# Expert 0's down projection: from plain fp32 matmuls to split weights in three passes

## What was changed

Expert 0's down units are no longer in `WHOLE`, the set of units that are used raw. So ScalarE and VectorE split them too, they take places in the ring of `hi` and `lo`, and their raw buffers are freed by VectorE's subtraction and not by TensorE. Expert 0's hidden units are split into `hT_hi` and `hT_lo` like the others', with one more VectorE subtraction behind expert 1's `lo` units. The turns already split whatever isn't in `WHOLE`, so the four units are split there, ahead of expert 2's first three. The order of TensorE's work stays.

```diff
-WHOLE = {n for l in (0, 1) for n in [gu0(l, 0) + k for k in range(GU)] + [dn0(l, 0) + k for k in range(DN)]}
+WHOLE = {gu0(l, 0) + k for l in (0, 1) for k in range(GU)}
...
-        h0 = place("h0", [P, KF, P], F32, 28 * KB)
...
                 silu(0)
-                act.wait_ge(hT_ready, m0 + 1)
-                copy(h0[:, :, 0:T], slots(ps[:, 4:5, :])).then_inc(hT_hi_ready, 1)
+                h_hi(0)
                 turn(0)
...
                 for k in range(4, GU):
                     own_lo(gu0(layer, 1) + k)
+                h_lo(0)
                 route_gates(layer)
                 turn(0, gates=True)
...
-                    if c == 1:
-                        pe.wait_ge(hT_hi_ready, m0 + 1)
-                    elif c + m0:
-                        pe.wait_ge(hT_lo_ready, plus(c + (E - 1) * layer - (c > 0), i))
+                    if c + m0:
+                        pe.wait_ge(hT_lo_ready, plus(c + m0, i))
...
                 def down(c, step=0, i=0, units=range(DN), bank=2, parts=(hT_hi, hT_lo)):
-                    pe.wait_ge(hT_lo_ready, plus(c + (E - 1) * layer, i))
+                    pe.wait_ge(hT_lo_ready, plus(c + m0 + 1, i))
...
-                def down_first():
-
-                    pe.wait_ge(hT_hi_ready, m0 + 1)
-                    if m0:
-                        pe.wait_ge(y_copied, m0)
-                    for k in range(DN):
-                        n = dn0(layer, 0) + k
-                        wait_raw(pe, n)
-                        for h in range(2):
-                            ins = nc.tensor.matmul(ps[0:T, 2 + h, :], h0[:, k, 0:T], flat(raw_units(n))[:, h * BANK:(h + 1) * BANK],
-                                                   start=(k == 0), stop=(k == DN - 1))
-                        ins.then_inc(unit_used, 1)
-
                 gate_up_first()
                 turn_h(0)
                 gate_up(1)
                 gates_to_slots(layer)
                 turn_x(2)
-                down_first()
+                down(0)
                 turn_h(1)
```

More of the change, by code:

```diff
@@ L625, in overflow_dve @@
                 with dve.If(load > T * turn):
-                    dve.wait_ge(hT_lo_ready, (E - 1) * (layer + 1))
+                    dve.wait_ge(hT_lo_ready, E * (layer + 1))
                     dve.wait_ge(gates_done, layer + 1)
@@ L714, in overflow_pe @@
                     pe.wait_ge(y_copied, E * (layer + 1))
-                    pe.wait_ge(hT_lo_ready, (E - 1) * (layer + 1))
+                    pe.wait_ge(hT_lo_ready, E * (layer + 1))
                     expert(turn, 0)
```

## What the kernel has to compute

```python
def grouped_moe(x, router_w, router_bias, w_gate, w_up, w_down):
    ...
    gates = jnp.einsum('tk,tke->te', w, jax.nn.one_hot(expert_idx, N_EXPERTS, dtype=jnp.float32)).astype(x.dtype)
    y = jnp.zeros_like(xt)
    for e in range(N_EXPERTS):
        h = jax.nn.silu(xt @ w_gate[e]) * (xt @ w_up[e])
        y = y + gates[:, e:e + 1] * (h @ w_down[e])
    return y.reshape(bn, s, d)
```

## The kernel as it stood

| what | value |
|---|---|
| time, median of 3 runs | 1177.28 us (1177.07 to 1179.39) |
| time of the profiled execution | 1176.74 us |
| its span in the trace | 1175.1 us |
| TensorE matmul (PE) busy | 1085.5 us, 92% |
| VectorE (DVE) busy | 823.3 us, 70% |
| ScalarE (ACT) busy | 632.5 us, 54% |
| chain that ended last, by engine | PE 90%, DVE 6%, DMA 2% |
| mean granted TensorE clock | 0.97 |

### Profiler output for the unedited kernel

One profiled execution on the slowest core, in us unless ns is written; L12 is line 12 of the kernel. 1 busy time (PEld: TensorE's weight loads), 2 busy tenths in 40 slices (PEclk: granted clock), 3 DMA queues, 4 the chain that ended last, 5 costly groups with the idle time before them and its releaser, 6 DMA issues.

```text
span 1175.1 us, 15133 instructions
## 1 busy us (share of the span) xinstructions
PE 1085.5 (92%) x5326; PEld 854.7 (73%) x5326; DVE 823.3 (70%) x1010; ACT 632.5 (54%) x743; POOL 90.4 (8%) x93
## 2 busy tenths in 40 slices
PE   6999999899999999928999999999899999999950
PEld 5888888467777777717887888888657777777740
DVE  5454466688898898966516455436778899989947
ACT  5322333358888888842417332223347888888831
POOL 1000000101111110000000000000101111111102
PEclk9999999999999999968999999999999999999985
DMA  9234323689999999963304222421569999999933
GB/s 343 72 105 183 143 90 123 193 334 400 399 380 382 390 378 390 391 241 159 147 15 179 72 77 103 177 74 54 210 258 391 400 399 382 378 390 382 386 126 134
DMA packets 50014, 288.80 MB, mean 246 GB/s; under 512 B 9096, under 2 KB 9256, under 8 KB 20384
## 3 DMA queue, kind: packets, MB, share of 16 engines
q1 hardware_dynamic: 36960, 255.87, 56.5%
q0 software_dynamic: 8112, 16.77, 4.1%
q10 hardware_dynamic: 4880, 15.32, 3.6%
HBM read 277.07 MB, written 23.07 MB: 255 GB/s over the span
## 4 chain that ended last, share of the span: by engine, by line
PE 90%; DVE 6%; DMA 2%; ACT 1%; issue 1%; SPq 0%; ACTq 0%; DVEq 0%
PE ps L469 27%; PE ps L471 27%; PE ps L470 26%; PE ps L1765 2%; DVE hot L501 1%; DMA Y<-y_rows 1%; PE ps L1923 1%; PE ps L1671 1%; PE ps L1823 1%; PE ps L1841 1%; PE ps L1790 1%; PE ps L1689 1%; DVE stats L1239 1%; DVE lo L465 1%; PE ps L1660 1%; DVE X L1247 1%
## 5 line engine op out<-in xcount | busy, mean ns | idle before, releaser
L465 DVE TENSOR_TENSOR lo<-raw,hi 128x1024 fp32r<-128x1024 f32 x312 | 366.7, 1219 | 94.2 <-ACT hi L454 92.5
L454 ACT ACTIVATE hi<-raw 128x1024 fp32r<-128x1024 f32 x312 | 314.8, 1055 | 136.0 <-PE ps L471 80.2
L469 PE MATMUL ps<-hi,xgT_hi 128*112 128x512 f32 x480 | 189.9, 396 | 0.0
L471 PE MATMUL ps<-hi,xgT_lo 128*112 128x512 f32 x480 | 188.7, 393 | 0.0
L470 PE MATMUL ps<-lo,xgT_hi 128*112 128x512 f32 x480 | 187.3, 390 | 0.0
L465 DVE TENSOR_TENSOR lo<-raw_more,hi 128x1024 fp32r<-128x1024 f32 x128 | 153.3, 1220 | 35.5 <-ACT hi L454 33.9
L454 ACT ACTIVATE hi<-raw_more 128x1024 fp32r<-128x1024 f32 x128 | 132.1, 1056 | 68.1 <-DMA raw_more<-in_w_moe 49.0
L469 PE MATMUL ps<-xT_hi,hi 128*128 128x512 f32 x320 | 127.4, 398 | 10.5 <-DVE lo L465 8.9
L470 PE MATMUL ps<-xT_lo,hi 128*128 128x512 f32 x320 | 125.3, 392 | 0.0
L471 PE MATMUL ps<-xT_hi,lo 128*128 128x512 f32 x320 | 125.1, 391 | 0.0
L471 PEld LDWEIGHTS ps<-hi,xgT_lo 128*112 128x112 f32 x480 | 83.8, 175 | 26.1
(11 more groups left out here) (192 smaller groups left out, 1426.6 us busy)
## 6 DMA issues: line engine op xcount, KB each, us to landing
raw<-in_w_moe SPq DMA_DIRECT2D x128, 1024.0 KB, 13.0
raw_more<-in_w_moe SPq DMA_DIRECT2D x64, 1024.0 KB, 12.5
raw<-in_w_dense SPq DMA_DIRECT2D x39, 1024.0 KB, 5.0
Y<-y_rows SPq DMA_DIRECT2D x16, 512.0 KB, 7.0
x_rows<-X ACTq DMA_DIRECT2D x8, 512.0 KB, 2.6
xT_raw<-in_x_t SPq DMA_DIRECT2D x4, 512.0 KB, 6.3
X<-in_x SPq DMA_DIRECT2D x1, 2048.0 KB, 10.0
mix_par<-in_ln_par ACTq DMA_DIRECT2D x4, 512.0 KB, 8.5
```

The costliest lines, as they stand in the source:

```text
L454: nc.scalar.activation(hi[:, s, :], flat(raw_units(n)), ACT.Copy).then_inc(hi_ready, 1)
L465: eng.tensor_tensor(lo[:, s, :], flat(raw_units(n)), hi[:, s, :], ALU.subtract).then_inc(lo_ready, 1)
L469: nc.tensor.matmul(out_, a_hi, b_hi, start=first, stop=False)
L471: return nc.tensor.matmul(out_, a_lo, b_hi, start=False, stop=last)
```

## A guess before measuring

TensorE was taken as the bound: expert 0's down projection falls from 7.03 to 5.5 us, about 1.4 a layer; a stall of 0 to 0.4 leaves 1.1 to 1.4. Forecast 1174.7 us, 8 in 10 between 1173.3 and 1176.8.

## On the chip

Change in run time: -0.31%.

The changed kernel takes 1174.32 us (median of 13 runs) against 1177.79 us of the kernel before, measured beside it (13 runs). The ratio is 0.9969, with a 95% interval of 0.9957 to 0.9981, which is 2.2 to 5.1 us faster. One run of 1634.84 us, with a mean granted TensorE clock of 0.646, is not in the ratio. The profiled execution took 1174.33 us, its span is 1172.6 us (before: 1175.1).

What follows compares the result with a forecast made beforehand.

Steps and rivals of the forecast that it cites:

- TensorE sets the pace: Around expert 0's down projection TensorE streams experts without a recorded wait; 7.03 us becomes 5.5, saving about 1.4 a layer.
- The added splits hide: Four added splits a layer on ScalarE and VectorE: ScalarE waits there and hides its share; VectorE ends at 880.4.
- The prediction's strongest rival: Splits slow to about 1.5 us beside ScalarE's, VectorE hands over near 883, each layer loses about 1.2 us: 1179.7 us.
- VectorE and TensorE meet at the low part of expert 2's tokens: Before expert 2, VectorE ends at 880.4, TensorE's down projection at 880.1 plus transposes: stall 0 to 0.4 us a layer.
- Raw buffers come free earlier, which costs nothing: Raw buffers of expert 0's down units are released earlier; a side effect given no cost.
- no row shows TensorE stopping later to give the gain back: Later in the expert stage TensorE has no recorded stop, so the 2.8 us saved in all is not given back.

## Review

### Why the prediction was right, and the step it missed

The forecast was 1174.7 us (1173.3 to 1176.8), the time is 1174.32.

- *TensorE sets the pace, and three passes cost it less for expert 0's down projection than plain fp32: 5.5 us instead of 7.0 a layer, a gain of about 1.4.* This is the main cause, and it held: the projection went from 6.87 to 5.57 us in layer 1 and to 5.67 in layer 0, 2.50 us in all. Counted from expert 0's transposes to expert 1's, where no low clock disturbs, it is 19.39 us instead of 20.76, 1.37 a layer. With TensorE's products put back to plain fp32 and all else of the change left in, the projection took 6.87 us again and the kernel 0.9999 (0.9988 to 1.0009) of the time before.
- *The added splits hide.* They did: the kernel with plain fp32 products put back does all of them and is no slower than the kernel before. That run has the early release of the raw buffers too. The prediction's strongest rival, splits of 1.5 us beside ScalarE's that make each layer 1.2 us longer, did not come: VectorE's took 1.22 us each, as before.
- *VectorE and TensorE meet at the low part of expert 2's tokens, with a stall of 0 to 0.4 us.* There is no stall. The forecast had VectorE ready 5.8 us after the projection's start (880.4 - 874.57) and it was 5.3 (878.65 - 873.35), because its instructions start about 0.1 us before their predecessors have ended (872.30 against 867.76 + 4.63 = 872.39), which adding up single durations doesn't see. That the limit is near is shown: with one pass of three left out, TensorE waited 1.06 us there in layer 1, and only 0.54 of the 1.8 us came off.
- *Raw buffers come free earlier, which costs nothing; no row shows TensorE stopping later to give the gain back.* This is the step that missed. It is true of the changed kernel, but the early release was put down as a side effect, and it is what keeps the gain. With three passes as in the change and the raw buffers of the four units held until TensorE had used them, the projection was as short (5.57 us), and the kernel took 1.0010 (0.9999 to 1.0021) of the time before: no gain at all. The forecast gave the early release no worth, so it was luck for it that the change brings the release with it.

Why it needs both can be read from the waits of ScalarE, which splits each unit first. Over 253 to 500 us, layer 0, in the kernel before (us in total, times, longest):

```profile
ACT hi L454 <- DMA raw_more<-in_w_moe: 23.7, 25, 1.7
ACT hi L454 <- DMA raw<-in_w_moe: 13.9, 23, 2.0
ACT hi L454 <- PE ps L471: 5.0, 8, 1.8
```

and in the changed kernel:

```profile
ACT hi L453 <- PE ps L470: 22.2, 72, 0.4
ACT hi L453 <- DMA raw_more<-in_w_moe: 5.8, 7, 1.4
...
ACT hi L453 <- DMA raw<-in_w_moe: 1.6, 3, 0.6
```

Before, weights land just when ScalarE wants them (37.6 us of waiting for transfers). In the changed kernel ScalarE waits mostly for TensorE to free a split buffer, and 7.4 us for transfers. The kernel before issues the first transfer of the extra raw buffers every 17.8 us (283.67 to 461.49 in ten turns) while TensorE takes 17.66 a turn (270.98 to 482.86 in twelve): its weights fall behind by a tenth or so a turn, and TensorE shows no wait before the stage is over. With the early release the transfers' turns are 17.64 us (282.44 to 458.82 in ten), as TensorE's.

With three passes and the buffers held, the margin runs out: TensorE's turns of 18.2 us (306.01 to 324.21) appear, and the stage from the second expert to the last grows from 243.7 to 246.2 us in layer 0. More than TensorE's shorter time is in this. In layer 0 of the run with the buffers held TensorE ends the projection at 253.03 us, 0.28 earlier than the kernel before (253.31), and the transfer behind it goes out 0.28 earlier too. But the next one for the extra buffers goes out 1.5 us later, at 267.41 instead of 265.88. The queue with the buffers held,

```profile
253.91 0.94 SPq L738 DMA_DIRECT2D raw_more<-in_w_moe  x2
255.11 9.09 SPq L738 DMA_DIRECT2D raw<-in_w_moe  x4
267.41 5.04 SPq L738 DMA_DIRECT2D raw_more<-in_w_moe  x2
```

and in the kernel before:

```profile
255.39 8.28 SPq L738 DMA_DIRECT2D raw<-in_w_moe  x4
265.88 4.84 SPq L738 DMA_DIRECT2D raw_more<-in_w_moe  x2
```

Against the end of the projection that is 1.8 us later in layer 0, and 2.3 in layer 1 (895.77 - 881.75 against 893.17 - 881.44). Two things stand ahead of it. VectorE, with four more units to split first, comes to the last four of expert 2's gate and up units at 252.28 instead of 249.73. And from 246 to 254 us the transfers moved 118 GB/s instead of 176. No run holds the buffers with TensorE's products in plain fp32. So it is shown that the gain needs the early release, but how much of the margin TensorE's shorter time takes, and how much the added splits behind held buffers, stays open. That a margin is used up turn by turn is read from these traces; no run varied it in steps.

That the kernel before was this close to its weights stood in its page, where ScalarE's splits of the extra raw buffers have 49.0 us of idle time ended by transfers:

```profile
L454 ACT ACTIVATE hi<-raw_more 128x1024 fp32r<-128x1024 f32 x128 | 132.1, 1056 | 68.1 <-DMA raw_more<-in_w_moe 49.0
```

The prediction counted TensorE's own waits, of which there were none from the second expert on. But ScalarE's waits say only that the margin is small: with the buffers held they are 39.6 us from 253 to 500 us, hardly more than the 37.6 before.

The 1 us or so by which the measured ratio lies beyond the 2.5 to 2.7 us of the two projections is inside its interval, and not explained further. The difference of the two spans, 2.5 us, is in part a balance of chance. In layer 0 of the changed kernel's first profile a low clock from 233 to 236 us (0.56) took the gain back, and at the start of layer 1's experts this profile is 0.5 us behind that of the kernel before (839.29 against 838.75). By 859.53 (against 860.68) it has 1.7 us back, because TensorE's clock stayed up in expert 0's gate and up. A second profile of the changed kernel, with the low clock there, has a span of 1173.2 us.

### What to carry to other kernels

A gain on the engine that sets the pace can be lost if what feeds it has no margin left: look not only at that engine's waits but at the waits of the engine in front of it, and if those are ended by transfers, ask when the transfer's buffer comes free. A format change that moves a buffer's release from the consumer to a copy ahead of it, as here, brings both at once. And where a product is short, three passes in the split format can cost TensorE less than one in plain fp32, if other engines have room for the split.

### What the runs showed of the hardware

A plain fp32 product of 512 columns cost TensorE 2 x 0.43 = 0.86 us, three fp32r passes of the same shape 3 x 0.23 = 0.69 us, both at the full granted clock. The Trainium skill (FP8 and Floating Point Precision, TensorE Precision Notes) states that true fp32 goes through the array in four passes, high and low halves of both operands against each other. The traces show two records for a product and no passes inside them; 0.86 to 0.69 is 1.25, near the 4 to 3 that an estimate by that page would give.

TensorE's recorded busy time hides shortage: with the raw buffers held until TensorE had used them, layer 0 shows 245.33 us busy in the 246 us from 254 to 500 us and one wait of 0.6 us, and the stage is 2.5 us longer than in the kernels with 246.00. Each matmul's record of 0.39 us covers the start of the next one at 0.23 us, and small gaps with it.

The granted clock falls in expert 0's gate and up, behind the short waits for VectorE's one-hot tiles, but not in each execution: in layer 1 it is 0.88 and 0.90 in the two windows from 846 us before the change, 1.00 and 1.00 in one profile of the changed kernel and 0.86 and 0.93 in the other. The fp32 pieces start 0.85 us apart at the lower level (1.2 GHz) and 0.43 apart at the full one (2.4 GHz), and eight of them took 5.36 us or 3.67. In layer 0 of the profile in which it stayed up there, it fell one stage later, behind a wait of 2.35 us for expert 0's hidden product: 0.56 from 233 to 236 us, and the stretch to expert 1's transposes took 20.97 us instead of 19.39. The Trainium skill (TensorE: Matmul & The Clock Gate, What's actually happening) states that the same kernel starts with 6, 11 or 14 matmuls at the low level, differing from run to run. The profiles here show the like in the middle of a kernel, so a difference of 1.7 us between two single traces is no evidence for a change.
